# A hybrid decoder layer on eight cores: a wait for TensorE's own last product in place of three short products ahead of the first k panel

**Profile.** How to read it: one execution, slowest core, us unless ns; L and a number is a source line. 1 busy time by engine, 2 the same in 40 slices (tenths; PEclk the granted TensorE clock), 3 DMA queues, 4 the chain that set the end, 5 groups by cost and what they waited for, 6 DMA issues and landing times.

```text
span 220.7 us, 3949 instructions; the slowest of 8 cores (218.5 to 220.7 us)
## 1 busy us (share of the span) xinstructions
PE 212.7 (96%) x1596; PEld 204.7 (93%) x1596; DVE 171.5 (78%) x326; ACT 113.3 (51%) x145; POOL 141.9 (64%) x79
## 2 busy tenths in 40 slices
PE   7999999999999999999999999999999999999980
PEld 7999999999999999999999999999999888888870
DVE  2566639999999995897999999992994695405675
ACT  4456387432745829977462487446453368331010
POOL 2547668997719899179668119999878906280131
PEclk9999999999999999999999999999999999999998
DMA  6999996999565556965398550555564554500022
GB/s 139 267 312 307 333 331 211 255 294 349 183 202 183 193 192 229 316 218 172 73 289 329 190 190 3 190 190 193 171 223 181 190 190 193 187 3 0 0 95 95
DMA packets 7921, 43.37 MB, mean 196 GB/s; under 512 B 864, under 2 KB 992, under 8 KB 3680
## 3 DMA queue, kind: packets, MB, share of 16 engines
q1 hardware_dynamic: 7904, 43.13, 59.6%
HBM read 42.08 MB, written 1.05 MB: 195 GB/s over the span
## 4 chain that ended last, share of the span: by engine, by line
PE 96%; DVE 1%; issue 0%; DVEq 0%
PE banks L425 60%; PE banks L448 9%; PE banks L577 7%; PE banks L579 7%; PE banks L578 7%; PE banks L468 3%; PE banks L434 2%; PE banks L535 1%; PE banks L559 1%; DVE residual L1150 0%; DVE residual L1143 0%; DVEq L153 0%; DVE bn L1136 0%; PE banks L567 0%; DVE residual L1132 0%
## 5 line engine op out<-in xcount | busy, mean ns | idle before, releaser
L794 POOL TENSOR_TENSOR w_split<-w_stage,w_split 128x1024 fp32r<-128x1024 f32 (+1 forms) x46 | 110.2, 2419 | 32.3 <-ACT w_split L634 32.1
L425 PE MATMUL banks<-x_hi,w_split 128*128 128x256 f32 (+1 forms) x480 | 85.8, 280 | 0.0
L634 ACT CAST w_split<-w_stage 128x2048 fp32r<-128x2048 f32 (+1 forms) x32 | 59.4, 1858 | 30.2 <-DMA w_stage<-in_weights 12.2
L425 PEld LDWEIGHTS banks<-x_hi,w_split 128*128 128x128 f32 x480 | 74.1, 188 | 0.0
L945 DVE SCALAR_TENSOR_TENSOR banks<-conv_in,columns,banks 128x256 f32<-128x256 f32 x174 | 70.7, 486 | 0.0
L425 PE MATMUL banks<-x_lo,w_split 128*128 128x256 f32 (+1 forms) x240 | 67.1, 280 | 0.0
L425 PEld LDWEIGHTS banks<-x_lo,w_split 128*128 128x128 f32 x240 | 45.1, 188 | 0.0
L889 DVE TENSOR_TENSOR w_split<-w_stage,w_split 128x2048 fp32r<-128x2048 f32 x8 | 20.6, 2570 | 17.3 <-ACT w_split L634 17.3
L577 PE MATMUL banks<-w_split,y_split 128*128 128x512 f32 (+1 forms) x70 | 26.4, 377 | 0.0
L579 PE MATMUL banks<-w_split,y_split 128*128 128x512 f32 (+1 forms) x70 | 26.1, 373 | 0.0
L578 PE MATMUL banks<-w_split,y_split 128*128 128x512 f32 (+1 forms) x70 | 25.9, 370 | 0.0
(11 more groups left out here) (118 smaller groups left out, 304.6 us busy)
## 6 DMA issues: line engine op xcount, KB each, us to landing
w_stage<-in_weights SPq DMA_DIRECT2D x30, 1024.0 KB, 5.9
out_rows<-in_out_rows SPq DMA_DIRECT2D x1, 1536.0 KB, 11.5
start_stage<-in_start SPq DMA_DIRECT2D x4, 272.0 KB, 6.2
start_stage<-in_start SPq DMA_DIRECT2D x2, 544.0 KB, 10.4
start_stage<-in_start SPq DMA_DIRECT2D x4, 256.0 KB, 6.7
start_stage<-in_start SPq DMA_DIRECT2D x2, 512.0 KB, 11.3
w_stage<-in_weights SPq DMA_DIRECT2D x2, 512.0 KB, 13.9
mem_stage<-in_mem SPq DMA_DIRECT2D x1, 1024.0 KB, 23.1
```

What stands on the lines that cost most here:

```text
L425: m = pe.matmul(dst, w, v, start=(n == 0), stop=(n == len(terms) - 1))
L634: act.copy(whl[:, j % WR, 0, e], wstage[:, j % WR, e]).then_inc(w_hi, 1)
L794: pool.tensor_tensor(whl[:, j % WR, 1, e], wstage[:, j % WR, e], whl[:, j % WR, 0, e].bitcast(F32), ALU.subtract).then_inc(w_lo_pool, 1)
```

**Starting point.**

- median of 3 runs (lowest to highest): 221.45 us (220.95 to 222.18)
- profiled execution, its own time: 222.43 us
- its span, slowest core (5): 220.7 us
- spans of the eight cores: 218.5 to 220.7 us
- mean granted clock of the cores: 0.991 to 0.997
- PE busy: 212.7 us (96%)
- DVE, POOL, ACT busy: 171.5, 141.9, 113.3 us
- share of PE in the chain that ended last: 96%
- the three short products (L482): x3, 0.4 us busy, 45.6 to 45.8 us

**Computes.**

```python
h = x @ w_in + b_in            # (2048, 1024) x (1024, 5632)
c_a, c_glu, c_gate, g_u, g_v, g_gate, xq, x_gate = split(h)
y_conv = silu(layernorm(causal_depthwise_conv31(c_a * sigmoid(c_glu)) + conv_b))
y_gmlp = gelu(g_u) * (tril(ws) @ layernorm(gelu(g_v)) + bs)      # per head, chunks of 128
k, v = split(mem @ w_kv + b_kv)                                  # 256 memory tokens, 4 heads
y_xatt = softmax(xq @ k.T * 128 ** -0.5) @ v
y = concat([y_conv * silu(c_gate), y_gmlp * silu(g_gate), y_xatt * silu(x_gate)]) @ w_out + b_out
x = layernorm(2 ** 0.25 * x + y)
```

**Change tried.** In the function that projects panel `j` on TensorE, for `j == 6` alone, the three products go, and a wait for `panel_done` to reach 6 comes in their place.

```diff
@@ -478,8 +478,7 @@
                     for split in mem_split:
                         pe.wait_ge(split, 1)
 
-                    for _ in range(3):
-                        pe.matmul(PS[:, 0, 0:P // 2], ones[:, 0:P], ones[:, 0:P // 2], start=True, stop=True)
+                    pe.wait_ge(panel_done, j)
                 if j < 6:
```

**Forecast.** The prediction took TensorE to bound the kernel where the change acts. A drain of about 0.39 us replacing products of 0.26 us loses 0.13 us: 221.45 + 0.13 = 221.6 us, range 220.9 to 222.3.

**Effect.** New time over old: 1.0057, so slower.

The changed kernel takes 223.06 us (median of 20 runs), the kernel before 222.17 us (20 runs); the ratio is 1.0057, 95% interval 1.0034 to 1.0079: slower by 0.9 us in these medians, by 1.3 us in the ratio. Four of the changed kernel's 20 runs and one of the other's took over 240 us, as far as is on record with a lower granted clock on one die; they are in the two medians (222.93 and 222.16 us without them) and in no ratio, mean or count. The means are 223.21 and 221.95 us; three runs of 224.5 to 224.6 us, in each of which the slowest core had a span of 222.7 or 222.8 us, lift the first of them, and without these three the means are 0.94 us apart. The base of the forecast, 221.45 us, was the median of three runs and lies low among the twenty.

What follows compares the result with a forecast made beforehand.

Steps and rivals of the forecast that it cites:

- The base of the forecast: Whole kernel: time of the kernel before, taken as 221.45 us, to which the predicted loss of 0.13 us was added.
- TensorE bounds the stretch: Behind the two panels of k: TensorE busy for 152.80 of 152.8 us at the full clock, so it sets the time.
- The three products: Head of the first k panel: removing the three products with ones was claimed to save 0.26 us of TensorE's time.
- the drain: Head of the first k panel: waiting for the last product of the panel before was claimed to cost about 0.39 us.
- The sum of the local terms: Head of the first k panel: drain about 0.39 us against products 0.26 us, a loss of 0.13 us.
- The 0.13 us by which a weight load leads its product: First k weights: load begins 0.13 us ahead of its product, a lead no longer hidden after the drain.
- So whatever is added or taken away at the head of the first k panel shifts everything behind it: Head of the first k panel: a change there shifts the end of the kernel with it, 0.13 us here.
- 48 products at 0.118 us: First k panel: pace from 45.87 put the last start near 51.42, giving 0.1 us for the semaphore's way back.
- The rival that was named: Behind the drain: stall lowers the granted clock for some microseconds, about 223.5 us; slower by over 0.5% got 0.09.

Runs made afterwards that it cites:

- run 4: Not a follow-up run: the words occur only in "can run 4% apart", said of two cores with 285 against 274 products in 32 us.

**Why the prediction was wrong.**

**The main cause.** The time came out above the range of 220.9 to 222.3, and slower by 0.57% where "within 0.5%" had been given 0.87. Run again, the changed kernel took 222.77 us, above the range as well, but slower by 0.29% only (0.02 to 0.57), so that the slowdown is clear and its passing 0.5% is not. The exchange of the three short products for the wait, at the head of panel 6, costs 0.17 us directly. The larger part is that it changes how often TensorE runs the next eight panels at the longer of two stable paces, 5.65 in place of 5.44 us for 48 products of 256 columns at the same granted clock of 1.00, a difference of 1.8 us by the end of the kernel. Counted by spans of 219.8 us or more (a long core), 14% of the core executions of the kernel before are at the long pace, and 45% of the changed kernel's on the same chip; in the first set of its runs it was 60%. The metric is the slowest of eight cores: with the products 8 of 25 runs had no long core, at 221.0 us in the mean against 222.4 for the others; with the wait alone no run of 24 escaped. That gives an estimate of 0.17 + 8/25 x 1.4 = 0.6 us for the whole change, where the means on one chip were 0.67 apart. The first set's larger 1.3 us holds three runs of 224.5 us or more; in the one of them that was profiled the slowest core had lost 1.9 us to a wait in the first panels, ahead of the change.

**What held.** TensorE bounds the stretch, and it waits for no other engine behind the head: true in both kernels, where the distance from the first k product to the last of the kernel takes only two values, 166.2 and 168.0 us. The three products were put at 0.26 us and the drain at 0.39, a loss of 0.13; the head went from 0.38 to 0.55 us, a loss of 0.17 us. Against 0.13 us with both left out, the three products measure 0.25 us and the drain (the wait until TensorE's own last product is done) 0.42. The sum of the local terms was right to 0.04 us. The 0.13 us by which a weight load leads its product was read from the starts of two products; the loads themselves start 0.12 to 0.13 us ahead in the trace, so it holds.

**The step that failed.** It is this: "So whatever is added or taken away at the head of the first k panel shifts everything behind it": that took the stream behind the head to be rigid, to be shifted but not changed, and put the effect of the head on the pace behind it at nothing, without a reason. It isn't rigid: with the same wait put ahead of the three short products the head grew by 0.38 us, and the kernel took 0.9943 of the time of before (0.9920 to 0.9966), with all eight cores of the profiled execution at the short pace. With the three short products kept and the wait added ahead of panel 8, the eight cores were all at the long pace behind it, and the ratio was 1.0035 (1.0006 to 1.0064). Leaving out products and wait alike took 0.25 us off the path and brought no gain that could be told from zero (ratio 1.0007, 0.9984 to 1.0030), with 28% of the core executions at long spans.

**What the trace of before had shown.** The rows that the prediction used came from core 5, at 220.7 us the slowest, the others ending at 218.5 to 219.6. From 58 to 90 us it had 274 products where the others had 284 or 285; the difference of pace stood there to be read. "48 products at 0.118 us" was taken as the engine's pace, when seven cores ran at 0.113. The base was an error of the same origin: 221.45 us, from three runs, lies between the times of runs with and without a long core; over twenty runs the median is 222.17. This alone used up most of the range above the forecast.

**The rival that was named** was a fall of the granted clock behind the stall, to about 223.5 us. The time comes near, the mechanism is refuted: the clock is 1.00 on every core of the changed kernel from 44 to 90 us, across the wait and behind it, on long and short ones alike.

**What stays open.** Why one order of starts locks into 113 ns and another into 118. In both profiled executions of the changed kernel the distance from the last product of panel 5 to the first of k was 548 or 549 ns on the nine cores that then took the short pace, and 550 to 558 ns on the seven that took the long one; this separates them without a miss, but is a pattern, not a cause. The two kinds differ even one product earlier, before the wait acts. Core 5 (short) and core 2 (long) of the changed kernel, the last two products of panel 5 (start, us, engine, line, operation):

```profile
44.73 0.30 PE L425 MATMUL banks<-x_lo,w_split 128*128 128x286 f32 x1
44.87 0.29 PE L425 MATMUL banks<-x_hi,w_split 128*128 128x286 f32 x1
...
45.00 0.29 PE L425 MATMUL banks<-x_lo,w_split 128*128 128x286 f32 x1
45.12 0.29 PE L425 MATMUL banks<-x_hi,w_split 128*128 128x286 f32 x1
```

The last two starts of panel 5 are 137 or 138 ns apart on the nine and 128 to 133 on the seven. With other heads the same distances led elsewhere: of eight cores with both products and wait left out, three came with 137 and four with 128 or 129 ns, and all seven took the short pace. So it looks as if the place in a repeating pattern of starts at which panel 5 ends, together with what comes next, selects the pace; no run set that place on purpose, and this isn't shown. How many short products are needed behind a wait, and how wide, was not tried. Nor is it known why the three short products guard against the long pace, and why a drain ahead of panel 8 brought it to every core. The share of each term isn't exact either: 0.17 us is measured, the rest is put down to the pace by the counts of cores.

**What to carry to other kernels.**

On several cores, read the number of products per stretch on every core and not busy share or clock: two cores, both 100% busy at clock 1.00, can run 4% apart (285 against 274 products in 32 us). A small edit at the head of a long uniform stream has to be judged by the pace behind it, and by how often each pace comes up over many core executions, since the slowest core sets the time and one trace shows each core once. Three runs were too few for the base as well: 221.45 us, where 20 gave 222.17. Here a drain directly ahead of wide products was bad and a drain followed by three short ones good (four runs); elsewhere it has to be measured.

**What the runs showed of the hardware.**

- A stream of weight load and 256-column product had two stable paces at a granted clock of 1.00, 113 and 118 ns. Each lasted up to some 400 products, until a product of another shape or a drain came. The Trainium skill, "TensorE: Matmul & The Clock Gate", section "Back-to-back issue gap", gives N / 2.4 + 2.5 ns for a single isolated gap, which is 109 ns for N = 256. Both measured paces lie above it. They are of a stream with weight loads, for which the section has no figure at this width; it doesn't speak of a second value.
- TensorE waiting for its own last product: 0.55 us from the start of a 286-column product to the start of the next, where 0.13 is the pace of the stream. The profile calls 0.26 us of it idle. Ahead of panel 8, between 256-column products, the same wait made the distance 0.38 us, in place of 0.11.
- The pace behind a drain depended on what came next: directly behind it 256-column products ran at the long pace on 7 of 16 cores in two profiled executions ahead of panel 6, and on 8 of 8 ahead of panel 8; with three 64-column products between, on none of 8.
